# Casts of the sample states on GpSimd instead of ScalarE, and sample units of the last head slightly closer

### What does this kernel compute?

```
num = (q k^T * dw) v + inter_w * (C0 q)
h   = num / max(|den|, exp(-m))
C   = decay * C0 + sum_s w_s v_s k_s^T
```

```
yb = (sigmoid(o) * h * silu(z)) @ w_br_mlstm
merged = sigmoid(ga) * ya + sigmoid(gb) * yb + sigmoid(gc) * yc
y  = x + rmsnorm(merged @ w_out, g_post)
```

### What does the change do?

Two things. The `cast` branch moves from ScalarE's walk of the list to GpSimd's, with the same waits, the same source and the same destination; `act.copy` becomes `pool.tensor_copy`. On GpSimd it stands behind the issue of the weight loads that are due at that step. And the planner takes 11.4 instead of 12.4 for the period of the units of head 3 (5.4 instead of 6.4 ahead of the cast, the 6.0 between cast and unit stay).

```diff
--- before.py
+++ after.py
@@ -21,6 +21,7 @@
 BRANCHES = (("wp", 8, "ga"), ("wm", 16, "gb"), ("wc", 8, "gc"))
 BORDER = (0, 2, 1)
 PERIOD = 12.4
+LASTP = 11.4
 
 
 def pairs(p):
@@ -64,7 +65,7 @@
         jobs += [(3.5, ("q", h, 3, 2), [("preA", h)]), (3.5, None, [("preB", h)]), (3.5, None, [("preC", h)])]
         for r in range(4):
             for kc in range(4):
-                jobs += [(PERIOD - 6.0, None, [("cast", h, r, kc)]), (6.0, None, [("unit", h, r, kc)] + [("fin", h)] * (r == 3 and kc == 3))]
+                jobs += [((LASTP if h == 3 else PERIOD) - 6.0, None, [("cast", h, r, kc)]), (6.0, None, [("unit", h, r, kc)] + [("fin", h)] * (r == 3 and kc == 3))]
         jobs.append((7.0, None, [("post", h)]))
     due = 0.0
 
@@ -1013,15 +1014,6 @@
                         if u >= 2:
                             act.wait_ge(s_ym[u % 2], 16 * (u // 2))
                         copy_out(step, yf[u % 2][:])
-                    elif kind == "cast":
-                        _, h, r, kc = step
-                        u = h * 16 + r * 4 + kc
-                        act.wait_ge(s_c0l[u % 3], 16 * (u // 3 + 1))
-                        if u == 0:
-                            act.wait_ge(*full(("sav", 1)))
-                        elif u >= 2:
-                            act.wait_ge(s_fnum, u - 1)
-                        act.copy(out=C0b[u % 2][:], in_=C0f[u % 3][:]).then_inc(s_c0b, 1)
                     elif kind == "post":
                         h = step[1]
                         if h:
@@ -1589,7 +1581,16 @@
                         behind = max(wbefore[k], key=lambda o: wstep[o])
                         pool.wait_ge(*full(wlast[behind]))
                         w_load(k)
-                    if kind == "kvl":
+                    if kind == "cast":
+                        _, h, r, kc = step
+                        u = h * 16 + r * 4 + kc
+                        pool.wait_ge(s_c0l[u % 3], 16 * (u // 3 + 1))
+                        if u == 0:
+                            pool.wait_ge(*full(("sav", 1)))
+                        elif u >= 2:
+                            pool.wait_ge(s_fnum, u - 1)
+                        pool.tensor_copy(out=C0b[u % 2][:], in_=C0f[u % 3][:]).then_inc(s_c0b, 1)
+                    elif kind == "kvl":
                         n = step[1]
                         if n == 0:
                             pool.wait_ge(s_hn, 19)
```

### What did one profiled run look like?

How to read it: one execution, slowest core, us unless ns; L and a number is a source line. 1 busy time by engine, 2 the same in 40 slices (tenths; PEclk the granted TensorE clock), 3 DMA queues, 4 the chain that set the end, 5 groups by cost and what they waited for, 6 DMA issues and landing times.

```text
span 2291.1 us, 36986 instructions; the slowest of 8 cores (2275.2 to 2291.1 us)
## 1 busy us (share of the span) xinstructions
PE 2160.2 (94%) x13295; PEld 1162.5 (51%) x13338; DVE 798.3 (35%) x1575; ACT 612.9 (27%) x1004; POOL 119.7 (5%) x220
## 2 busy tenths in 40 slices
PE   4999999988999889998999988989999999999998
PEld 2665554544445444543445444556666666666543
DVE  3423422145233552325522367642222222222225
ACT  4354331144321443124420353311111111111122
POOL 0100001000000000000000000000000000000000
PEclk9999999999999999999999999999999999999999
DMA  9988749846786668647684778756343434333646
GB/s 255 231 183 177 161 114 169 141 124 185 253 230 176 190 177 257 187 108 190 220 229 113 176 196 219 207 137 150 62 77 61 78 62 69 70 61 64 159 81 238
DMA packets 84687, 357.24 MB, mean 156 GB/s; under 512 B 10258, under 2 KB 18194, under 8 KB 62866
## 3 DMA queue, kind: packets, MB, share of 16 engines
q0 software_dynamic: 39552, 139.64, 35.5%
q1 hardware_dynamic: 40210, 197.94, 25.6%
q10 hardware_dynamic: 4752, 17.30, 2.3%
HBM read 395.45 MB, written 95.29 MB: 214 GB/s over the span
## 4 chain that ended last, share of the span: by engine, by line
PE 78%; DMA 8%; DVE 5%; ACT 4%; issue 4%; DVEq 0%; SPq 0%; ACTq 0%; POOL 0%; POOLq 0%
PE ps L504 74%; DMA s_C0f<-sC 3%; DMA s_W<-w_kv 2%; ACT s_C0b L1024 2%; DMA s_KV<-ckT 1%; PE ps L511 1%; DVE s_sA L1226 1%; DMA s_W<-w_in 1%; DVE s_gbc L1420 1%; PE ps L758 1%; DVE s_C0f L1467 1%; DMA s_xt<-xm 1%; ACT s_Cb L1009 1%; PE ps L670 1%; PE ps L803 1%
## 5 line engine op out<-in xcount | busy, mean ns | idle before, releaser
L504 PE MATMUL ps<-s_hT,s_W 128*128 128x384 bf16 x4608 | 791.7, 328 | 10.5 <-DVE s_hT L1280 7.0
L504 PEld LDWEIGHTS ps<-s_hT,s_W 128*128 128x128 bf16 x4608 | 450.3, 98 | 312.4 <-issue 24.2
L504 PE MATMUL ps<-s_W,s_hT 128*128 128x512 bf16 x2304 | 525.3, 384 | 9.1 <-ACT s_R L869 4.6
L504 PEld LDWEIGHTS ps<-s_W,s_hT 128*128 128x128 bf16 x2304 | 223.3, 99 | 283.7 <-issue 36.4
L1467 DVE SCALAR_TENSOR_TENSOR s_C0f<-s_C0f,s_dsall,ps 128x512 f32<-128x512 f32 x256 | 174.1, 743 | 196.0 <-PE ps L803 195.7
L504 PE MATMUL ps<-s_W,s_hp 128*128 128x512 bf16 x1024 | 225.8, 379 | 0.0
L869 ACT ACTIVATE s_bs<-ps 128x384 bf16<-128x384 f32 x144 | 70.6, 490 | 547.5 <-PE ps L504 547.5
L1515 DVE TENSOR_TENSOR s_bt<-ps,s_bs 128x384 f32<-128x384 f32 x96 | 53.6, 558 | 323.1 <-PE ps L504 323.1
L504 PEld LDWEIGHTS ps<-s_W,s_hp 128*128 128x128 bf16 x1024 | 98.3, 98 | 118.9 <-issue 4.5
L1550 POOL DMA_DIRECT2D s_W<-w_in x112 | 62.8, 564 | 1637.0 <-PE ps L504 1544.7
L1024 ACT CAST s_C0b<-s_C0f 128x2048 bf16<-128x2048 f32 x64 | 121.1, 1892 | 52.4 <-DMA s_C0f<-sC 52.3
(11 more groups left out here) (236 smaller groups left out, 1451.1 us busy)
## 6 DMA issues: line engine op xcount, KB each, us to landing
s_C0f<-sC SPq DMA_DIRECT2D x64, 1024.0 KB, 9.5
Cs<-s_C0f SPq DMA_DIRECT2D x64, 1024.0 KB, 5.9
s_W<-w_in POOLq DMA_DIRECT2D x96, 512.0 KB, 7.3
s_W<-w_in POOLq DMA_DIRECT2D x16, 2048.0 KB, 17.7
s_hp<-hps ACTq DMA_DIRECT2D x32, 512.0 KB, 7.0
s_xt<-xm SPq DMA_DIRECT2D x9, 1024.0 KB, 17.4
s_xt<-xp SPq DMA_DIRECT2D x8, 1024.0 KB, 11.6
s_KV<-ckT POOLq DMA_DIRECT2D x16, 512.0 KB, 16.3
```

The source lines that it names most:

```text
L504: ins = pe.matmul(out, lhsT=lhs[n], rhs=rhs[n], start=(n == 0), stop=(n == len(lhs) - 1))
```

### How long did it take before?

| what | value |
|---|---|
| median of 3 runs | 2296.24 us |
| the profiled execution | 2292.91 us |
| its span on the slowest core, core 4 | 2291.1 us |
| spans of cores 0 to 7 | 2290.7, 2277.9, 2290.3, 2275.2, 2291.1, 2275.5, 2279.6, 2290.4 us |
| VectorE busy | 798.3 us (35%) |
| ScalarE busy | 612.9 us (27%) |
| GpSimd busy | 119.7 us (5%), all but four small memsets in issuing DMAs |
| HBM traffic of the core | 395 MB read, 95 MB written |

### What was expected?

TensorE, busy 94% of the span, was taken as the bound, with its waits. 41 + 8 - 3 + 9 - 9 = 46 us off the profiled 2292.9 gave 2246.9, so 2250 for the median; range 2226 to 2272.

### Faster or slower?

Run time went down by 1.7%.

The changed kernel takes 2261.46 us (median of five runs), the kernel before 2295.56 us in the same comparison: a ratio of 0.9833 with a 95% interval of 0.9813 to 0.9852, 34 us less by the medians and 38 by the ratio. One of the five executions of the changed kernel fell in a slower state (2458.33 us, with a granted clock of about 0.89 on one die); such executions are left out of every ratio and interval, but not of the medians. The forecast was 2250 us, 46 us less, with a range of 2226 to 2272.

A forecast was written before the change was run, and what follows sets the result against it.

The forecast's parts named there:

- `kT` waits, 41: TensorE's waits for ScalarE's copy of transposed keys, 480 to 1500 us, go once casts leave ScalarE: 41 us gained.
- `by_s` and the clock, 9 + 8: End of state work: by_s stall and its clock loss go, 9 us; clock behind kT gaps recovers, 8 us.
- Cast on GpSimd, 2.4 us, and late loads, -3: Each cast takes 2.4 us on GpSimd, mostly hidden; behind late state loads it is exposed, 3 us lost.
- Weight loads behind casts, 0: Weight loads queued on GpSimd behind casts waiting for late states stay covered by refilled slots: cost nothing.
- What `LASTP` costs, -9: Last head's shorter period brings units closer: 5.5 us lost to transfers and 3.5 to VectorE, 9 in all.
- The rule: VectorE instructions with two SBUF inputs and GpSimd instructions reading SBUF contend; an addition grows by up to the cast's length.
- the second (casts and VectorE hold each other up): Rival: GpSimd casts delay VectorE in the last head, costing 19 us; 27 us gained, 2269 us; chance 0.12.
- The third: Rival: transfers bind the last head, so only heads 0 to 2 gain, 35 us; 2261 us; chance 0.11.
- two-operand VectorE instructions that grow: Sign named as wrong: VectorE instructions with two SBUF operands taking longer than before; additions took 0.54 us.

The follow-up runs named there:

- e3: Kernel before with casts kept on ScalarE but put behind the kT copy of their slot, last head's period 11.4: 0.9824, 2260.4 us.
- e5: Kernel before with only the order changed: a cast due at a kT copy stands behind it, still on ScalarE, period 12.4: 0.9814.
- e2: Kernel before with only the last head's period changed to 11.4, casts staying on ScalarE: 1.0009.
- e1: Kernel before with only the casts moved to GpSimd, last head's period staying 12.4: 0.9855, 2266.94 us.
- e11: Kernel before with casts behind the kT copy on ScalarE, period 12.4, last head's post step due at 18.0 instead of 7.0 us: 0.9794, 2250.35 us.
- e12: Changed kernel, casts on GpSimd, with period back at 12.4 and last head's post step due at 18.0 instead of 7.0 us: 0.9843, 2266.24 us.
- e9: The changed kernel once more, unedited, against the kernel before: 0.9830, 2261.28 us.
- e10: Same file as e5, unedited, against the kernel before on the same chip as e9: 0.9807, 2256.00 us.

### Why was the prediction near, and by what it missed?

By its own terms, against the ledger (36.8 us less in the stretch, where the sum had 46):

- **`kT` waits, 41.** Measured 40.8. The reading of one place (a copy that stands behind a cast) held for all 23, and e3 and e5 confirm it from the other side.
- **`by_s` and the clock, 9 + 8.** The 6.8 went as forecast. The clock I had at up to 3.4 behind `by_s` and 8 elsewhere, up to 11.4 in all. What the stretch gained beyond its waits, 36.8 - (64.8 - 34.7), is 6.7 us; the granted clock of the whole span rose from 0.987 to 0.991 (medians of the cores), an estimate of 9 us of 2291. The forecast of 0.99 or more on every core came out.
- **Cast on GpSimd, 2.4 us, and late loads, -3.** The cast takes 1.92, near the lower bound. `C0b` waits rose by 2.5 us in the ledger. Their place and size as I named them, 10 us and most of it between 1330 and 1420, did not come: from 1300 to 1500 us they are 0 to 3.9 us on the eight cores (core 3: 0.8 of its 5.2).
- **Weight loads behind casts, 0.** GpSimd waited 430.6 us for states, up to 21 us at a time, with weight loads queued behind them, and between 480 and 1500 us no wait of TensorE for weights followed. The cover that was worked out was enough.
- **What `LASTP` costs, -9.** Too high by about 5. I laid 5.5 us on transfers and 3.5 on VectorE; it is 3.0 us for `yTp` and 1.1 for `pvf`, and the waits for `C0b` in the last head, 0 to 3.9 us, are counted above. That e2 measures nothing, as if 9 were given and 9 taken, has another reason: there `kT` and `C0b` take 3 us each, and the first can't happen without casts ahead of `kT` copies.
- **The term that the sum lacked: VectorE held by GpSimd's casts.** This is the step that failed. The rule was weighed, its effect given as a rival with 0.12, and against it I wrote that nearly every cast must strike; so the sum itself had nothing. But a few strikes are enough. In the last head a held addition delays the update of `C0f`, and two casts at the entry of head 0 hold two small instructions that TensorE waits for within microseconds. In the ledger it is `C0f` +3.3, `PT` and `PT_s` +2.4: 5.7 us. The stretches of pairs with the same `LASTP` differ by 5.6 us (e3 and after), 11.2 (e5 and e1) and 14.3 (e11 and e12), waits for `C0b` and the clock included, so 5.7 is the part that is seen directly.
- **A second one: waits that come back.** `bz` and `R`, ScalarE's evacuations ahead of TensorE, rise from 9.3 to about 13 us in every kernel without `kT` gaps, whichever engine casts. My reading is that they were hidden while TensorE stood for `kT`. The forecast said that without the cast nothing else is late at that point; the point was right, the next ones weren't looked at. 3.6 us. Why they come back was not tested.

The sum with these sizes: 40.8 + 6.8 + 6.7 - 2.5 - 4.1 - 5.7 - 3.6 = 38.4, and 0.9 of small waits (issue, `gbc`) against it: 37.5, beside 36.8 measured. As the 6.7 is what the stretch gained beyond its waits, this is bookkeeping and no second proof. That the forecast came within 11 us of the time is in part luck: 9.3 us were missing from the sum, and about 5 too many stood in it for `LASTP`.

Of the rivals, the second (casts and VectorE hold each other up) had the mechanism, for 5.7 us of waits where it had 19, and only in part in its place: `C0f` in the last head, `PT` and `PT_s` at the entries of heads. The third predicted 2261, near the time measured, by a mechanism that isn't there: from VectorE's `s_wj` of head 3 to the end of the stretch takes 318.6 us instead of 328.6 (medians of the cores), so the last head gave 10 us, where this rival had nothing, and heads 0 to 2 gave 26.7, where it had 35. A time that fits is no proof of a cause. Of the signs named as wrong, "two-operand VectorE instructions that grow" came, and on core 3 the last head's waits for VectorE (5.8 + 3.4 + 1.2) reach 10.4 us.

The rule of the Trainium skill (SBUF — State Buffer, Who interferes with whom) holds in this trace, further than I had used it. It names as candidates not only instructions with two SBUF inputs, but also `cast` and `tensor_scalar`, when they run in a mode with two ports; and here `s_wj` and `s_n0Tb`, one of each kind, were held for 1.85 and 1.98 us. In which mode they ran no row shows. By the other rule of the Trainium skill (GPSIMD Engine Reference, Performance versus the Vector engine) the estimate for the cast was 3.1 us; the row has 1.92, and the measurement decides.

### What carries over to other kernels?

Where an engine of low load makes the critical one wait, look first at the order of its queue around that wait: here swapping two neighbours did what moving 122 us of work to another engine did, and by the medians of e9 and e10 5 us more. Before moving work to GpSimd, list what VectorE runs at those moments and which of it TensorE waits for soon; VectorE's busy time, which must not move, is the number that shows such holds at a glance. And when a large gap is closed, subtract something for the small ones behind it that it covered: here 3.6 us of 41.

### What did the runs show of the hardware?

- A GpSimd cast of 128 x 2048 float32 to bf16 takes 1.92 us, as long as on ScalarE (1.89); in pieces of 512, 0.61 each, 2.4 in all.
- While it runs, VectorE instructions with all operands in SBUF were seen to stand until it ended, even tiny ones: 0.22 us became 1.85 for 128 x 4, 0.28 (in e10) became 1.98 for a cast of 128 x 256, 0.54 became 2.28 for an addition of two SBUF operands. Once `s_wj` took 4.07 us, with two casts in a row under way (969.62 to 973.35 us on core 3). Instructions with one operand in PSUM and one in SBUF kept their 0.74.
- 64 casts on GpSimd added 32 us to VectorE's busy time and 64 more another 27: about half a microsecond each, of which TensorE saw 5.7 us in the first case.
